# Three small moves in a decoder step on eight cores: VectorE takes four copies, a row sum goes earlier, the last norm is arranged anew

## The chip, the cores and the metric

The program runs on all 8 cores of one Trainium2 chip, each core with its own share of the tokens and all of the weights. The metric is the device time of the slowest core, in microseconds (us). A core has a matrix engine (TensorE, PE in the rows; its weight loads stand apart as PEld), a vector engine (VectorE, DVE), an activation engine (ScalarE, ACT), GpSimd (POOL) and a queue that issues transfers (SyncE, SP). They run side by side and meet at semaphores.

## What is computed

One layer of a hybrid decoder for 1024 prompt tokens and 8 requests of 4 new tokens. Cut to the parts that matter here:

```python
h = h + 0.5 * swiglu(rmsnorm(h, g_ff1), w1_gate, w1_up, w1_down)
z = rmsnorm(h, g_mix) @ w_in          # query latent, kv latent (rms, cached), rotary key, conv input
ckv = rmsnorm(z[kv], g_kv); kpe = rope(z[rotary], pos)
pr = softmax(where(causal, (q_nope.k_nope + q_pe.kpe) * SCALE, -1e30))     # 8 heads
att = pr @ v
c = silu(layernorm(conv(glu(z[conv]))))
h = h + concat(att, c) @ w_o
h = h + 0.5 * swiglu(rmsnorm(h, g_ff2), w2_gate, w2_up, w2_down)
h = h + sigmoid(rmsnorm(h, g_ple) @ w_pg + b_pg) * (p @ w_pp)
y = rmsnorm(h, g_final)
```

All data are float32.

## The kernel before

Each core computes the first feed-forward block and the key and value latents for all 1028 tokens, and everything behind them for its own 128 prompt tokens and 4 new ones (132 columns, `ME`). Activations lie transposed: 8 chunks of 128 features on the partitions, tokens along the free axis. The 1028 tokens are cut into row blocks of 368, 368 and 292 (`r` = 0, 1, 2). Each engine has its program written out by hand, in a fixed order, with a semaphore wait ahead of each step that needs another engine's result; so the order of the lines of one engine is the order in which it works, and whatever stands behind a waiting instruction waits too.

Three places matter here.

**The input projection.** TensorE makes a list of tiles (`D_ORDER`): for row block 0 the rotary key `("k", 0)` and the two latent chunks `("c0", 0)` and `("c1", 0)`, then `n1`, a matmul with ones that sums the squares of row block 1 over the partitions, then `("k", 1)`, `("c0", 1)`, `("c1", 1)`, then `n2`, the same for row block 2, and so on. The tiles take four banks in turn: a tile can start when the tile four places ahead of it has been taken out (`one_free`). VectorE takes them out in `latent_out`: for a rotary tile three instructions (`kpe`, `kpe_low`, and their sum), for a latent chunk one. Ahead of `n1` and `n2` VectorE must add the 8 chunks of squares down to one, in `norm_sum(r)`: three adds, of which the last writes `red`.

**The last heads of the attention.** For head `u` TensorE transposes the probabilities in two halves into banks 4 and 5 (`t_tile`, L933), ScalarE copies each half out into `PT` (`t_out`, L1406), and TensorE multiplies them with the values (`values`, L943). VectorE scales the result by the inverse sum (`values_out`, L2066). In the same stretch runs the layer norm of the convolution: ScalarE takes a square root (L1459), VectorE its reciprocal (L2091) and the scaling of `cacc` (L2093), and ScalarE the Silu (`conv_out`, L1431). The root, the exponential and Silu each need a table load of ScalarE ahead of them.

**The final stage.** The last gated addition goes chunk by chunk: VectorE scales, ScalarE takes the sigmoid (L1506), VectorE multiplies and adds to `h_me` (L2138). ScalarE squares each chunk (`into_norm`, L1481), TensorE sums the squares (L999), ScalarE takes the root (`me_root_`, L1485), VectorE the reciprocal (`me_recip`), and eight VectorE instructions (L2141) make `ng` = `h_me` x gain x reciprocal root, chunk by chunk. SyncE stores `ng` in two halves (L439), each as soon as its four chunks are there.

Of the kernel before, what the change touches and what calls it, by code (L numbers as in the profile page):

```python
# [11 lines left out]
P = 128  # L12
# [6 lines left out]
KC = D_MODEL // P  # L19
# [4 lines left out]
HEADS = 8  # L24
# [24 lines left out]
KH = KC // 2  # L49
# [24 lines left out]


NEG_MAX, EXP_SUM, INV_SUM, EPS_AT, SAMPLE, UNUSED = 0, HEADS, 2 * HEADS, 3 * HEADS, 3 * HEADS + 1, 3 * HEADS + 8
N_STAT = UNUSED + 3


DOWN = NRB * KC  # L80
# [16 lines left out]
B7_AT = {0: ("K21",), 1: ("O",), 2: ("K30",), 3: ("K31",), 4: ("W",)}  # L97
B7_AFTER = {1: ("OT",), 4: ("LS",), 5: ("LQ",)}
V_FIRST = 5
TN_EARLY, IN_FLIGHT, LANES = 6, 2, 4  # L100
CONV_BEFORE, CONV_AMID, CONV_PEAK, CONV_HEAD = 44, 14, 20, (10, 12, 12, 12)

# [82 lines left out]
def program(nc, xT, ffw, wkv_d, winq_d, winc_d, stream, qup_d, uk_d, uv_d, ukT_d, gains, kcs_d, qcs_d, ident_d,  # L185
# [110 lines left out]
    def sem(name):  # L296
# [42 lines left out]
    gate_scaled, gate_silu, ff_hid, h_ff = (sem(n) for n in ("gate_scaled", "gate_silu", "ff_hid", "h_ff"))  # L339
    pp_out, pg_scaled, pg_gate, pg_added, h_ple = (  # L340
        sem(n) for n in ("pp_out", "pg_scaled", "pg_gate", "pg_added", "h_ple"))
    y_ready, y_out, out_state = sem("y_ready"), sem("y_out"), sem("out_state")
    dve_step = sem("dve_step")

# [19 lines left out]
    def _(sp):  # L364
# [70 lines left out]
                sp.dma_start(pown[:, :, :], pown_d).then_inc(pown_in, 16)  # L435

        for x in range(2):
            sp.wait_ge(y_ready, KH * (x + 1))
            sp.dma_start(yT[:, KH * x:KH * (x + 1), :], ng[:, KH * x:KH * (x + 1), :]).then_inc(y_out, 16)  # L439
        sp.wait_ge(y_out, 2 * 16)  # L440

# [63 lines left out]
    def _(pe):  # L505
# [485 lines left out]
        def norm_me(n):  # L991

            if n == 0:
                pe.wait_ge(b7_free, len(B7_ORDER))
            for c in range(KC):
                pe.wait_ge(sq_me_ready, KC * n + c + 1)
                if n and c == 0:
                    pe.wait_ge(me_rstd, n)
                last = nc.tensor.matmul(ps[:, 7, 0:ME], ones[:, :], sq_me[:, c, :], start=(c == 0), stop=(c == KC - 1))  # L999
            last.then_inc(me_sum, 1)  # L1000
# [64 lines left out]
    def _(act):  # L1065
# [373 lines left out]
        for u in range(HEADS):  # L1439
            for x in range(2):  # L1440
                if u >= 2 and x == 0:

                    act.wait_ge(av_ready, u - 1)
                n = T_ORDER.index((u, x))
                t_out((u, x), PT[:, u % 2, 512 * x:512 * (x + 1)], ps[:, 4 + n % 2, :])
            for name in B7_AT.get(u, ()):
                b7_out(name)
            if u == 5:
                act.wait_ge(b7_free, B7_ORDER.index("LS") + 1)
                act.wait_ge(out_state, 4 * 16)  # L1450
                nc.scalar.activation(lnsq, cacc[:, :, :], ACT.Square).then_inc(ln_sq, 1)
            if u + 2 < HEADS:
                exponentials(u + 2)
            for name in B7_AFTER.get(u, ()):
                if name[0] != "L":
                    b7_out(name)
            if u == 5:
                act.wait_ge(b7_ready, B7_ORDER.index("LQ") + 1)
                nc.scalar.activation(ln_rstd[:, :], ps[:, 7, 0:UW], ACT.Sqrt, scale=1.0 / CONV_CH,  # L1459
                                     bias=stat[:, EPS_AT:EPS_AT + 1]).then_inc(b7_free, 1)  # L1460
            if u == 6:
                act.wait_ge(ln_scaled, 1)
                conv_out(0)
# [10 lines left out]
        def into_norm(c, g0, n):  # L1474

            if g0 is not None:
                nc.scalar.activation(ng[:, c, :], h_me[:, c, :], ACT.Copy, scale=gain[:, g0 + c:g0 + c + 1])\
                    .then_inc(ng_ready, 1)
            if n and c == 0:
                act.wait_ge(me_sum, n)  # L1480
            nc.scalar.activation(sq_me[:, c, :], h_me[:, c, :], ACT.Square).then_inc(sq_me_ready, 1)  # L1481
# [22 lines left out]
        for o in range(KC):  # L1504
# [3 lines left out]
            if o:  # L1508
                act.wait_ge(h_ple, o)
                into_norm(o - 1, None, 2)  # L1510
        act.wait_ge(h_ple, KC)
        into_norm(KC - 1, None, 2)
        me_root_(2)

    @block.vector
    def _(ve):
# [412 lines left out]


        ve.wait_ge(one_free, 4 + Y_OWN)
        latent_out("k", 0)
        norm_sum(1)
        latent_out("c0", 0)
        gain_low(1, 2, G_MIX)
        latent_out("c1", 0)
# [118 lines left out]
        def peak(u):  # L2055
            ve.wait_ge(s_ready, u + 1)
            nc.vector.reduce_max(stat[:, NEG_MAX + u:NEG_MAX + u + 1], psf[:, 1024 * (u % 2):1024 * (u % 2 + 1)], AX.X,
                                 negate=True).then_inc(s_max, 1)

        def values_out(u):  # L2060
            inv = stat[:, INV_SUM + u:INV_SUM + u + 1]
            ve.wait_ge(s_exp, u + 1)
            step.hit(nc.vector.reciprocal(inv, stat[:, EXP_SUM + u:EXP_SUM + u + 1]))
            step.sync()
            ve.wait_ge(av_ready, u + 1)
            nc.vector.tensor_scalar(attq[:, u * VH:(u + 1) * VH], ps[:, 6, u * VH:(u + 1) * VH], inv, None, ALU.mult)\  # L2066
                .then_inc(av_out, 1)
# [4 lines left out]
        for u in range(HEADS):  # L2072
# [4 lines left out]
            if u == 3:  # L2077
                assert not taps
                step.sync()
                nc.vector.memset(stat[:, UNUSED:UNUSED + 1], 0.0).then_inc(conv_done, 1)  # L2080
            values_out(u)
            if u == 4:

                ve.wait_ge(b7_ready, B7_ORDER.index("LS") + 1)
# [44 lines left out]
        for o in range(KC):  # L2129
# [6 lines left out]
            nc.vector.tensor_tensor(t, t, ppo[:, o, :], ALU.mult).then_inc(pg_added, 1)  # L2136
            ve.wait_ge(pg_added, o + 1)
            nc.vector.tensor_tensor(h_me[:, o, :], h_me[:, o, :], t, ALU.add).then_inc(h_ple, 1)  # L2138
        me_recip(2)
        for o in range(KC):  # L2140
            nc.vector.scalar_tensor_tensor(out=ng[:, o, :], in0=h_me[:, o, :], scalar=gain[:, G_FIN + o:G_FIN + o + 1],  # L2141
                                           in1=rstd_me[:, :], op0=ALU.mult, op1=ALU.mult).then_inc(y_ready, 1)

    ctx.close()

# [119 lines left out]
```

## Time and profile before

| | us |
|---|---|
| median of 3 runs | 1056.42 |
| lowest and highest of them | 1053.43, 1056.69 |
| the profiled execution | 1049.32 |
| its span, slowest core (core 2) | 1047.5 |
| spans of the 8 cores | 1044.4 to 1047.5 |

The span is the time from the first to the last instruction of a core; the profiled execution took 1.8 us more than that. It was 7.1 us shorter than the median of the runs, so times of the trace are used for differences only. In rows of the trace the first number is the start in us from the beginning of the span, the second the length, and what stands in brackets at the end is how long the engine had been idle before and which instruction of which engine ended that.

### The profile page before, as it was taken

What the parts mean: (1) busy time and instruction counts of PE and PEld (TensorE: products, weight loads), DVE (VectorE), ACT (ScalarE), POOL (GpSimd) and SP (SyncE); (2) the same over time, 40 slices, a digit from 0 to 9 for tenths busy, and PEclk for the clock granted to TensorE, in tenths of its full rate; (3) what the DMA queues carried; (4) which work ended last, traced back from release to release, by engine and by line L of the source; (5) the groups of instructions that cost most, each with busy time, mean ns of one, the idle gap of its engine ahead of it and who ended that gap; (6) DMA issues with size and microseconds to landing.
All of it is one profiled execution on the core that took longest, in us unless ns stands there. A gap on an engine that the chain in (4) does not pass through costs nothing.

```text
span 1047.5 us, 16517 instructions; the slowest of 8 cores (1044.4 to 1047.5 us)
## 1 busy us (share of the span) xinstructions
PE 1025.4 (98%) x6803; PEld 979.8 (94%) x6803; DVE 661.5 (63%) x1244; ACT 352.6 (34%) x656; POOL 57.1 (5%) x53
## 2 busy tenths in 40 slices
PE   6999999999999999999999999999999999999997
PEld 5999999999999999999999999999895468999997
DVE  4798667676767767677666676768969763101014
ACT  6652241412424133241322414236445346200014
POOL 0000000000000000000000000002237500000000
PEclk9999999999999999999999999999999999999999
DMA  8302121111212012120221211111841233999970
GB/s 201 88 14 67 42 81 31 52 41 41 81 32 66 25 53 69 41 71 15 58 60 41 82 31 50 42 42 67 266 146 50 86 132 121 295 292 293 293 228 22
DMA packets 38943, 99.75 MB, mean 95 GB/s; under 512 B 4818, under 2 KB 8546, under 8 KB 37939
## 3 DMA queue, kind: packets, MB, share of 16 engines
q1 hardware_dynamic: 35924, 92.30, 29.7%
q0 software_dynamic: 1712, 4.80, 1.6%
q10 hardware_dynamic: 1232, 1.60, 0.6%
q8 instruction: 54, 0.88, 0.3%
q14 instruction: 21, 0.17, 0.1%
HBM read 97.86 MB, written 0.82 MB: 94 GB/s over the span
## 4 chain that ended last, share of the span: by engine, by line
PE 90%; DVE 5%; DMA 2%; ACT 1%; issue 1%; ACTq 0%; SPq 0%; DVEq 0%
PE ps L509 21%; PE ps L510 21%; PE ps L508 21%; PE ps L1008 8%; PE ps L699 5%; PE ps L1018 4%; DMA h<-in_xT 2%; PE ps L1057 1%; PE ps L974 1%; PE ps L905 1%; PE ps L943 1%; PE ps L833 1%; DVE n_lo L1546 1%; PE ps L860 1%; DVE h L1671 1%
## 5 line engine op out<-in xcount | busy, mean ns | idle before, releaser
L508 PE MATMUL ps<-n_hi,blo 128*128 128x292 f32 (+1 forms) x656 | 207.6, 316 | 10.4 <-DVE n_lo L1812 8.2
L509 PE MATMUL ps<-n_lo,bhi 128*128 128x292 f32 (+1 forms) x656 | 206.0, 314 | 0.0
L510 PE MATMUL ps<-n_hi,bhi 128*128 128x292 f32 (+1 forms) x656 | 206.0, 314 | 0.0
L509 PE MATMUL ps<-L,bhi 128*128 128x368 f32 (+1 forms) x528 | 168.7, 319 | 0.0
L510 PE MATMUL ps<-H,bhi 128*128 128x368 f32 (+1 forms) x528 | 168.7, 319 | 0.0
L508 PE MATMUL ps<-H,blo 128*128 128x368 f32 (+1 forms) x528 | 167.7, 318 | 0.5 <-issue 0.5
L1663 DVE SCALAR_TENSOR_TENSOR h<-ps,h 128x368 f32<-128x368 f32 (+1 forms) x240 | 118.6, 512 | 48.5 <-PE ps L510 48.5
L508 PEld LDWEIGHTS ps<-n_hi,blo 128*128 128x128 f32 x656 | 124.1, 189 | 11.4 <-issue 8.5
L1105 ACT ACTIVATE bhi<-raw 128x512 fp32r<-128x512 f32 x132 | 82.2, 625 | 153.0 <-PE ps L510 150.2
L509 PEld LDWEIGHTS ps<-n_lo,bhi 128*128 128x128 f32 x656 | 124.4, 190 | 0.3
L510 PEld LDWEIGHTS ps<-n_hi,bhi 128*128 128x128 f32 x656 | 124.5, 190 | 0.0
L1583 DVE TENSOR_TENSOR blo<-raw,bhi 128x512 fp32r<-128x512 f32 x132 | 88.8, 687 | 46.4 <-ACT bhi L1105 45.3
L508 PE MATMUL ps<-xh_T,blo 128*128 128x368 f32 x320 | 105.9, 331 | 0.6 <-DVE blo L1583 0.6
L1111 ACT ACTIVATE bhi<-bsum 128x512 fp32r<-128x512 f32 x60 | 37.0, 632 | 204.3 <-DVE s L1607 97.1
L510 PE MATMUL ps<-xh_T,bhi 128*128 128x368 f32 x320 | 105.8, 331 | 0.0
L509 PE MATMUL ps<-xl_T,bhi 128*128 128x368 f32 x320 | 105.5, 330 | 0.0
L508 PEld LDWEIGHTS ps<-H,blo 128*128 128x128 f32 x528 | 99.6, 189 | 0.9 <-DVE U L1652 0.7
L509 PEld LDWEIGHTS ps<-L,bhi 128*128 128x128 f32 x528 | 99.0, 188 | 0.1
L510 PEld LDWEIGHTS ps<-H,bhi 128*128 128x128 f32 x528 | 99.0, 188 | 0.0
L508 PEld LDWEIGHTS ps<-xh_T,blo 128*128 128x128 f32 x320 | 60.0, 188 | 1.0 <-DVE blo L1583 0.9
L509 PEld LDWEIGHTS ps<-xl_T,bhi 128*128 128x128 f32 x320 | 60.2, 188 | 0.0
L510 PEld LDWEIGHTS ps<-xh_T,bhi 128*128 128x128 f32 x320 | 60.0, 188 | 0.0
(253 smaller groups left out, 1440.8 us busy)
## 6 DMA issues: line engine op xcount, KB each, us to landing
raw<-in_ffw SPq DMA_DIRECT2D x132, 256.0 KB, 2.8
winc<-in_stream SPq DMA_DIRECT2D x48, 512.0 KB, 5.6
ring_z<-in_stream SPq DMA_DIRECT2D x36, 512.0 KB, 5.8
winc<-in_winc SPq DMA_DIRECT2D x4, 1024.0 KB, 16.9
winq<-in_winq SPq DMA_DIRECT2D x1, 1536.0 KB, 8.6
h<-in_xT ACTq DMA_DIRECT2D x4, 368.0 KB, 7.3
h<-in_xT SPq DMA_DIRECT2D x4, 368.0 KB, 7.1
h<-in_xT SPq DMA_DIRECT2D x1, 1168.0 KB, 16.9
```

The costliest lines, as they stand in the source:

```text
L508: nc.tensor.matmul(out, w_l, x_h, start=first, stop=False, skip_group_check=onto)
L509: nc.tensor.matmul(out, w_h, x_l, start=False, stop=False, skip_group_check=onto)
L510: return nc.tensor.matmul(out, w_h, x_h, start=False, stop=last, skip_group_check=onto)
L699: last = nc.tensor.matmul(out, w(c), x(c), start=(c == 0), stop=(c == chunks - 1))
L833: last = nc.tensor.matmul(ps[0:TH, b, :], qabs[:, x, :], tT[:, 4 * b:4 * (b + 1), x, :], start=(x == 0), stop=(x == C96 - 1))
L860: nc.tensor.matmul(out, PT2[:, pg, :], tN[:, pg, :], start=(pg == 0), stop=False)
L1008: last = nc.tensor.matmul(ps[:, 2 * (kind == "up") + g % 2, x * ME:(x + 1) * ME], w[:, c * P:(c + 1) * P], ng[:, c, :], start=(c == 0), st ...
L1018: last = nc.tensor.matmul(ps[:, 4 + o // 3, (o % 3) * ME:(o % 3 + 1) * ME], w[:, o * P:(o + 1) * P], hid[:, g % 2, x, :], start=(g == 0 an ...
L1105: nc.scalar.activation(bhi[(a.slot + k) % BLKS][:, :], half_raw[x], ACT.Copy).then_inc(blk_hi, 1)
L1111: nc.scalar.activation(bhi[w][:, :], s4[:, :] if k == 6 else bsum[w][:, :], ACT.Copy).then_inc(blk_hi, 1)
L1583: nc.vector.tensor_tensor(blo[w][:, :], src, bhi[w][:, :].bitcast(f32), ALU.subtract).then_inc(blk_ready, 1)
L1663: nc.vector.scalar_tensor_tensor(out=h[:, o, rows(r)], in0=bank(4 + y % 4, r), scalar=0.5, in1=h[:, o, rows(r)], op0=ALU.mult, op1=ALU.add ...
```

## The change

It has three parts.

1. VectorE runs `norm_sum(1)` ahead of `latent_out("k", 0)` instead of behind it.
2. For heads 6 and 7 (`LATE_HEAD` and up) ScalarE no longer copies the transposed probabilities. VectorE does, in a new function `late_copies(u + 1)`, called behind `values_out(u)` for `u` = 5 and 6.
3. In the final stage ScalarE multiplies chunks 0 to 6 by the final gain in the loop, into `ppo`, whose values have been used by then. For chunk 7 VectorE makes both the square (with a semaphore of its own, `sq_last`) and the product with the gain. ScalarE starts a small root on one column ahead of the last one (`root_ahead(2)`), which brings the table load with it. The eight last instructions become two, each over four chunks, that multiply `ppo` by the reciprocal root read four times over.

```diff
+LATE_HEAD = HEADS - 2
...
-            sp.wait_ge(y_ready, KH * (x + 1))
+            sp.wait_ge(y_ready, x + 1)
...
             for c in range(KC):
-                pe.wait_ge(sq_me_ready, KC * n + c + 1)
+                if n == 2 and c == KC - 1:
+                    pe.wait_ge(sq_last, 1)
+                else:
+                    pe.wait_ge(sq_me_ready, KC * n + c + 1)
...
                     act.wait_ge(av_ready, u - 1)
+                if u >= LATE_HEAD:
+                    continue
                 n = T_ORDER.index((u, x))
                 t_out((u, x), PT[:, u % 2, 512 * x:512 * (x + 1)], ps[:, 4 + n % 2, :])
...
+            if n == 2:
+                nc.scalar.activation(ppo[:, c, :], h_me[:, c, :], ACT.Copy, scale=gain[:, G_FIN + c:G_FIN + c + 1])\
+                    .then_inc(fin_ready, 1)
...
-        act.wait_ge(h_ple, KC)
-        into_norm(KC - 1, None, 2)
+        root_ahead(2)
         me_root_(2)
...
+        norm_sum(1)
         latent_out("k", 0)
-        norm_sum(1)
...
+        def late_copies(u):
+
+            for x in range(2):
+                n = T_ORDER.index((u, x))
+                ve.wait_ge(t_ready, n + 1)
+                nc.vector.tensor_copy(PT[:, u % 2, 512 * x:512 * (x + 1)], ps[:, 4 + n % 2, :]).then_inc(t_done, 1)
+
...
             values_out(u)
+            if LATE_HEAD <= u + 1 < HEADS:
+                late_copies(u + 1)
...
+        ve.wait_ge(h_ple, KC)
+        nc.vector.tensor_tensor(sq_me[:, KC - 1, :], h_me[:, KC - 1, :], h_me[:, KC - 1, :], ALU.mult).then_inc(sq_last, 1)
+        nc.vector.tensor_scalar(ppo[:, KC - 1, :], h_me[:, KC - 1, :], gain[:, G_FIN + KC - 1:G_FIN + KC], None, ALU.mult)\
+            .then_inc(fin_ready, 1)
         me_recip(2)
-        for o in range(KC):
-            nc.vector.scalar_tensor_tensor(out=ng[:, o, :], in0=h_me[:, o, :], scalar=gain[:, G_FIN + o:G_FIN + o + 1],
-                                           in1=rstd_me[:, :], op0=ALU.mult, op1=ALU.mult).then_inc(y_ready, 1)
+        for x in range(2):
+            c = slice(KH * x, KH * (x + 1))
+            ve.wait_ge(fin_ready, KC)
+            nc.vector.tensor_tensor(ng[:, c, :], ppo[:, c, :],
+                                    rstd_me[:, :].rearrange("p (a n) -> p a n", a=1).broadcast_to([P, KH, ME]), ALU.mult)\
+                .then_inc(y_ready, 1)
```

On VectorE, in the input projection, before (`kpe` and `kpe_low` take out the rotary tile of row block 0; `sq` and `red` are `norm_sum(1)`; `ckv` takes out a latent chunk):

```order
L1870 TENSOR_TENSOR kpe<-ps,rstd_early 32x368
L1872 TENSOR_TENSOR kpe_low<-ps,rstd_early 32x368
L1875 TENSOR_TENSOR kpe<-kpe,kpe_low 32x368
L1529 TENSOR_TENSOR sq<-sq 128x1472
L1531 TENSOR_TENSOR sq<-sq 128x736
L1535 TENSOR_TENSOR red<-sq 128x368
L1878 TENSOR_TENSOR ckv<-ps,rstd_early 128x368
```

The same place with the change (line numbers shift by a few lines):

```order
L1538 TENSOR_TENSOR sq<-sq 128x1472
L1540 TENSOR_TENSOR sq<-sq 128x736
L1544 TENSOR_TENSOR red<-sq 128x368
L1879 TENSOR_TENSOR kpe<-ps,rstd_early 32x368
L1881 TENSOR_TENSOR kpe_low<-ps,rstd_early 32x368
L1884 TENSOR_TENSOR kpe<-kpe,kpe_low 32x368
L1887 TENSOR_TENSOR ckv<-ps,rstd_early 128x368
```

The two groups of three have changed places; the chunk behind them stands where it stood.

On VectorE, from the output of head 5 (the first `attq` row) to that of head 7, with the change:

```order
L2082 TENSOR_SCALAR attq<-ps,stat 128x64
L2074 COPY PT<-ps 128x512 x2
L2109 RECIPROCAL ln_rstd<-ln_rstd 128x162
L2111 TENSOR_TENSOR cacc<-cacc,ln_rstd 128x648
L2079 RECIPROCAL stat<-stat 128x1
L2082 TENSOR_SCALAR attq<-ps,stat 128x64
L2074 COPY PT<-ps 128x512 x2
L2079 RECIPROCAL stat<-stat 128x1
L2082 TENSOR_SCALAR attq<-ps,stat 128x64
```

The four `COPY` rows are new and nothing else moved: those of head 6 stand ahead of the layer norm's reciprocal and scaling, those of head 7 behind the output of head 6.

On ScalarE, the last instructions before the change:

```order
L1506 ACTIVATE gs<-gs,gain 128x132
L1481 ACTIVATE sq_me<-h_me 128x132 x2
L1485 ACT_TABLE_LOAD
L1485 ACTIVATE rstd_me<-ps,stat 128x132
L2144 UNCONDITIONAL_BRANCH
```

and with it:

```order
L1516 ACTIVATE gs<-gs,gain 128x132
L1487 ACTIVATE ppo<-h_me,gain 128x132
L1491 ACTIVATE sq_me<-h_me 128x132
L1477 ACT_TABLE_LOAD
L1477 ACTIVATE stat<-stat 128x1
L1495 ACTIVATE rstd_me<-ps,stat 128x132
L2169 UNCONDITIONAL_BRANCH
```

The square of chunk 7 is gone from ScalarE, the product of chunk 6 with the gain has come in, and the table load now stands behind the square of chunk 6.

## Rows read from the trace of the kernel before

**Rows 1.** The page: busy time of each engine, and the chain by engine.

```profile
PE 1025.4 (98%) x6803; PEld 979.8 (94%) x6803; DVE 661.5 (63%) x1244; ACT 352.6 (34%) x656; POOL 57.1 (5%) x53
...
PE 90%; DVE 5%; DMA 2%; ACT 1%; issue 1%; ACTq 0%; SPq 0%; DVEq 0%
```

**Rows 2.** Busy us of each engine by stretch, then granted clock, DMA share, GB/s.

```profile
741.00:753.00 12.00, 11.63 (x67) 10.64 (x68) 11.77 (x19) 3.58 (x3) 2.05 (x2) 1.00 0.99 328
875.00:884.00 9.00, 7.57 (x66) 7.15 (x65) 2.71 (x6) 8.04 (x17) 0.00 (x0) 1.00 0.28 109
898.00:1020.00 122.00, 122.00 (x1087) 122.00 (x1086) 16.66 (x38) 9.43 (x22) 0.00 (x0) 1.00 0.94 286
```

**Rows 3.** Timeline of VectorE, input projection.

```profile
736.53 0.52 DVE L1870 TENSOR_TENSOR kpe<-ps,rstd_early 32x368 f32<-32x368 f32 x1
...
738.11 1.67 DVE L1529 TENSOR_TENSOR sq<-sq 128x1472 f32<-128x1472 f32 x1
...
740.78 0.54 DVE L1535 TENSOR_TENSOR red<-sq 128x368 f32<-128x368 f32 x1
...
751.98 0.46 DVE L1535 TENSOR_TENSOR red<-sq 128x292 f32<-128x292 f32 x1
```

**Rows 4.** TensorE there: one row of the timeline, two pieces of the chain.

```profile
741.37 0.89 PE L516 MATMUL ps<-red,ones 128*128 128x368 f32 x2 [0.86 <-DVE red L1535]
...
742.26 0.17 PE ps L723
...
753.00 0.49 PE ps L516 x2
```

**Rows 5.** Timeline of heads 6 and 7: TensorE, then ScalarE, then VectorE.

```profile
875.54 1.04 PE L933 MATMUL ps<-ident,pr 128*128 128x128 f32 x8
877.61 1.97 PE L943 MATMUL ps<-V,PT 128*128 128x64 f32 x16 [1.03 <-ACT PT L1406]
880.86 1.97 PE L943 MATMUL ps<-V,PT 128*128 128x64 f32 x16 [0.40 <-ACT PT L1406]
...
876.87 1.08 ACT L1406 ACTIVATE PT<-ps 128x512 f32<-128x512 f32 x2
877.97 1.28 ACT L1431 ACT_TABLE_LOAD   x1
880.12 1.08 ACT L1406 ACTIVATE PT<-ps 128x512 f32<-128x512 f32 x2
884.26 0.60 ACT L1406 ACTIVATE mix<-ps 128x512 f32<-128x512 f32 x1 [1.07 <-PE ps L928]
...
877.01 1.17 DVE L2091 RECIPROCAL ln_rstd<-ln_rstd 128x162 f32<-128x162 f32 x1 [2.06 <-ACT ln_rstd L1459]
878.21 0.83 DVE L2093 TENSOR_TENSOR cacc<-cacc,ln_rstd 128x648 f32<-128x648 f32 x1
879.69 0.28 DVE L2066 TENSOR_SCALAR attq<-ps,stat 128x64 f32<-128x64 f32 x1 [0.57 <-PE ps L943]
```

**Rows 6.** Timeline of the final stage: ScalarE, VectorE, SyncE.

```profile
1031.77 0.41 ACT L1506 ACTIVATE gs<-gs,gain 128x132 f32<-128x132 f32 x1 [0.69 <-DVE gs L2133]
...
1039.65 0.31 ACT L1481 ACTIVATE sq_me<-h_me 128x132 f32<-128x132 f32 x1 [0.49 <-DVE h_me L2138]
1039.98 1.28 ACT L1485 ACT_TABLE_LOAD   x1
1041.27 0.37 ACT L1485 ACTIVATE rstd_me<-ps,stat 128x132 f32<-128x132 f32 x1
...
1042.69 2.22 DVE L2141 SCALAR_TENSOR_TENSOR ng<-h_me,gain,rstd_me 128x132 f32<-128x132 f32 x8
...
1043.88 1.41 SPq L439 DMA_DIRECT2D out_yT<-ng  x2
```

**Rows 7.** Groups of VectorE instructions: busy us, mean ns of one.

```profile
L2057 DVE TENSOR_REDUCE stat<-ps 128x1 f32<-128x1024 f32 x8 | 9.8, 1225 | 13.8 <-PE ps L907 13.8
...
L2141 DVE SCALAR_TENSOR_TENSOR ng<-h_me,gain,rstd_me 128x132 f32<-128x132 f32 x8 | 2.2, 352 | 0.0
```

More of the change, by code:

```diff
@@ L76 @@
 NEG_MAX, EXP_SUM, INV_SUM, EPS_AT, SAMPLE, UNUSED = 0, HEADS, 2 * HEADS, 3 * HEADS, 3 * HEADS + 1, 3 * HEADS + 8
-N_STAT = UNUSED + 3
+N_STAT = UNUSED + 4
 DOWN = NRB * KC
@@ L341, in program @@
         sem(n) for n in ("pp_out", "pg_scaled", "pg_gate", "pg_added", "h_ple"))
+    fin_ready, sq_last = sem("fin_ready"), sem("sq_last")
     y_ready, y_out, out_state = sem("y_ready"), sem("y_out"), sem("out_state")
```

## The prediction, as it was recorded

> **What bounds the kernel now.** I read the page first: TensorE is busy for 1025.4 of 1047.5 us, and 90% of the chain that ended last runs through it [rows 1]. So an edit on VectorE or ScalarE can only shorten the places where TensorE stands still for them, and the end, where no TensorE work is left. I then asked for the busy time by stretch, to size these places: TensorE lacks 0.37 us of 12 in the stretch around `n1`, 1.43 us of 9 in the stretch of heads 6 and 7, and nothing in the 122 us from 898 to 1020 [rows 2]. That last row matters twice: a start that is earlier at 884 is kept to the end, since from there on TensorE works through without a gap; and its clock reads 1.00 in all three stretches, so no change of clock is in play. The timelines then show who is late at each place. The whole change can touch 0.86 us at `n1`, 1.43 us at the last heads, and the chain behind the last TensorE product, from the last sum in `h_me` (1039.6) to the end.
>
> **Part 1, the row sum.** VectorE's two groups of three take 738.11 - 736.53 = 1.58 us (rotary tile) and 740.78 + 0.54 - 738.11 = 3.21 us (`norm_sum(1)`) [rows 3]. TensorE waits 0.86 us for `red` and starts `n1` at 741.37 [rows 4]. With the order turned round, `red` is there 1.58 us earlier, at 739.74, before TensorE reaches `n1` (741.37 - 0.86 = 740.51). So this wait goes, all 0.86 us of it. Two things are late next.
>
> First the rotary tile `("k", 1)`: it takes the bank of `("k", 0)`, which VectorE now clears at 741.32 plus the usual step, 0.05 us (red ends 741.32, TensorE starts 741.37). Before, that tile's first matmul took over at 742.26 [rows 4]; now it can at about 741.5, with 0.1 to 0.2 us of wait in front of it. TensorE is then some 0.75 us ahead.
>
> Second, and this decides: `n2`. VectorE's work between the two sums is the same and in the same place, and there is no slack in it: 11.77 us busy of 12 [rows 2]. Its second `red` therefore still ends at 751.98 + 0.46 = 752.44 [rows 3]. TensorE came to the pair of `n2` at 753.00 before, just behind it [rows 4], and would now come at 752.25. It waits, and starts at 752.49. A pair that starts after a wait took 0.89 us at `n1`; in an unbroken stream `n2` took 0.49 with 292 columns [rows 4], which makes 0.62 for the 368 of `n1`, so starting after a wait costs 0.27 more. The pair then ends at 752.49 + 0.49 + 0.27 = 753.25 instead of 753.49. So 0.24 us are kept of 0.86; behind `n2` the chain runs through TensorE again. I take **0.25 us**, with 0.1 and 0.75 (all that `("k", 1)` leaves) as ends.
>
> **Part 2, the copies.** No row shows VectorE copying 128x512 out of a bank. It reads banks in two forms near by: 128x64 in 0.28 us [rows 5] and 128x1024 in 1.225 us [rows 7]. On a line between them 512 columns take 0.28 + 448 x 0.945 / 960 = 0.72 us. The ends are 0.36 (two columns at a time) and 1.225 (the larger row itself, above which nothing is in sight). Instructions of VectorE that follow one another without a wait overlap by (8 x 0.352 - 2.22) / 7 = 0.085 us [rows 6, 7], so the second of a pair starts 0.63 us behind the first. ScalarE's copy takes 0.60 [rows 5].
>
> The Trainium skill speaks against this part: "VectorE: DVE Perf Modes", section "The TRN2 errata", gives a copy from PSUM 120 + 512 cycles at 0.96 GHz on VectorE and 172 + 512 at 1.2 GHz on ScalarE, which I work out as estimates of 0.66 and 0.57 us, so each copy gets longer by the move. The row of ScalarE (0.60) agrees within 0.03. With 0.66 in place of 0.72 the tail below would gain 0.33 instead of 0.15, and the whole 1.68 us.
>
> What matters is when the copier is free. Head 6: its transposes start at 875.54 and the first half of them is through after half of 1.04 us [rows 5]. ScalarE, busy with a table load for the root, came only at 876.87. VectorE is idle then (2.06 us before 877.01) and can start at about 876.2. Its new waits for the transposes stand ahead of the layer norm, but what they wait for is there before the norm could begin at 877.01. From a copy's start to TensorE's start were 877.61 - 876.87 = 0.74 us, 0.14 beyond the copy; so TensorE starts head 6 at 876.2 + 0.72 + 0.14 = 877.06, 0.55 us earlier.
>
> Head 7 decides what is kept, and there VectorE is in its own way. Behind the two copies (876.2, 876.83, free at 877.46) stand the reciprocal and scaling of the layer norm, which ran from 877.01; they move by 0.45 and end at 879.04 + 0.45 = 879.49 instead of 879.04. Then come the inverse sum (about 0.16), `attq` of head 6 (at 879.65, where 879.69 before), and the first copy of head 7 at 879.85, done at 880.57. TensorE starts at 880.71 where it started at 880.86 [rows 5]: **0.15 us** kept. The work behind the copies on ScalarE does not stand in the way: its table load for Silu moves from 877.97 to about 877.0, its Silu waits for the scaling until 879.5 instead of 879.26, then runs through without the two copies (1.08 us less), and is done earlier than before. Per 0.1 us that a copy takes more, TensorE starts head 7 0.3 us later (two copies ahead of the layer norm, one behind it): the gain ends at a copy of 0.77. The end at 1.225 gives 0.15 - 3 x 0.505 = -1.37, the end at 0.36 gives +0.95 (the layer norm then is not delayed at all, and the one copy counts once on its own).
>
> **Part 3, the end.** In the loop ScalarE gets one more instruction per chunk, of the size of the sigmoid beside it (0.41 us or less); it idles 0.69 us there each time [rows 6], so the loop keeps its pace; without this cover it would cost up to 0.41 per chunk. The last square starts at the same moment on either engine, since both wait for the same sum in `h_me`. The table load started at 1039.98 behind that square and held the root back to 1041.27. Now it stands behind the square of chunk 6, which ended at 1039.65 - 0.49 = 1039.16 and moves by the new product, about 0.3: load from 1039.46 to 1040.74, then the small root, of which no row is in the group (at most the 0.37 of the large one; I take 0.2), then the true root at about 1040.95. The sum it waits for is there by then: the square ends at 1039.96 and the pair of `n1`, nearly three times as wide, took 0.89. Gain 0.3 (0.15 to 0.5).
>
> Behind the root the reciprocal keeps its 1041.27 to 1042.69. The eight instructions took 2.22 us. The two that replace them have 528 columns each; the same form with 648 columns took 0.83 [rows 5], so 0.83 - 120 x 0.00098 = 0.71, and the pair 0.63 + 0.71 = 1.34. Gain 0.88. The product and square of chunk 7 (two short instructions) run while ScalarE and TensorE make the root. The two stores now follow 0.63 us behind each other, where they were 1044.91 - 1043.88 = 1.03 apart; if they hinder each other that costs up to 0.4, and I take 0.1. SyncE has nothing else behind the stores, and GpSimd is idle here as in the last heads. Together 0.3 + 0.88 - 0.1 = **1.1 us** (0.7 to 1.4).
>
> **Sum.** 0.25 + 0.15 + 1.1 = 1.5 us, 0.14% of the kernel. The profiled execution would go from 1049.32 to 1047.8 us. Its time lies 7.1 us below the median of the runs; taking the difference to the median, 1056.42 - 1.5 = **1054.9 us**.
>
> **Rivals.**
> - The copy runs at two columns a cycle (0.36 us): part 2 gains 0.95, the sum is 2.3, 1054.1 us. Against it: no read of a bank in these rows goes below about 0.98 ns per column. The Trainium skill ("VectorE: DVE Perf Modes", "Why PSUM operands drop a tier") also has float32 from PSUM at the single rate.
> - The wait at `n1` is gained in full (0.75 instead of 0.25): 2.0, 1054.4 us. Against it: VectorE without slack up to the second `red`.
> - VectorE becomes the bound of the last heads: at 1.225 us a copy the tail loses 1.37, and the sum is -0.02, 1056.4 us. For it: VectorE then holds both the copies and the layer norm in one queue; against it: the 128x64 row.
> - Slower than before: the same place with a copy of more than 1.22 us, from where the loss passes the 1.35 us of parts 1 and 3. At 1.44 us, twice my price, the tail loses 2.0, and the kernel takes 1057.1 us. Slower by 0.3% would need 2.3 us a copy.
>
> **How the numbers follow.** Chances: forecast 0.62, fast copy 0.10, `n1` in full 0.10, VectorE as the bound 0.10, slower 0.08. About 0.3%, 3.2 us, is what a measurement of this kernel can tell from no change. No case leaves that band by its sum alone, and all gains together (0.75 + 0.95 + 1.4 = 3.1) just miss it; but the three runs shown spread over 3.26 us, so a true 1.5 to 3 us can be read as more than 0.3%. I give faster 0.14, same 0.80, slower 0.06. Range: the lowest run shown less 2.3 (the fast copy) gives 1051.1, the highest run with the slower rival's 0.65 gives 1057.3; I say 1051.0 to 1057.3. The likeliest case alone, with the ends of its terms (0.8 to 2.5, part 2 between 0 and 0.35), is 1053.9 to 1055.6 against the median.
>
> **What would show it.** In the trace after: no wait of TensorE at the first L516 row, and instead a short one ahead of `("k", 1)` and one of 0.2 to 0.5 us at `n2`, with VectorE still busy throughout; the first `COPY` at about 0.7 us near 0.7 us behind the start of head 6's transposes; TensorE's wait ahead of `values` about 0.5 us for head 6 and 0.8 for head 7 (1.03 and 0.40 before); the last root starting straight behind the small one; two 128x528 rows of 0.7 us; the second store issued about 1.2 us sooner after the last L1057 product. I am wrong on part 2 if a copy is not between 0.6 and 0.8 us, or if the layer norm does not follow straight behind the copies of head 6; on part 1 if TensorE does not wait at `n2`; on part 3 if the last root starts more than 0.5 us away from the end of the table load, or if the time from the second store's issue to the end of the span (1047.5 - 1044.9 = 2.6 before) grows by more than 0.3.

## The result, and the profile after

The five executions of the changed kernel's first series have a median of 1050.11 us, against 1056.42 before. In two of the five (1096.05 and 1121.9 us) one half of the chip ran at a lower clock; such executions are in none of the ratios and medians that follow, and only the cores of their other half are counted. The other three took 1047.55 to 1050.11; the ratio is 0.994, with a 95% interval of 0.9913 to 0.9967, and 0.994 of 1056.42 is 6.3 us less as well. Forecast were 1054.9 us and a gain of 1.5; measured were 6.3. The two profiled executions do not show that: 1049.32 us before, 1047.71 after, a gain of 1.6. So the same change is worth 1.6 us in one pair of numbers and 6.3 in the other, and this is what the experiments had to explain.

First the profile of the changed kernel, place by place. The page: TensorE's busy row and the chain by engine.

```profile
PE 1026.0 (98%) x6803; PEld 978.9 (94%) x6803; DVE 663.7 (63%) x1244; ACT 352.6 (34%) x659; POOL 54.9 (5%) x53
...
PE 89%; DVE 6%; DMA 2%; ACT 2%; issue 1%; SPq 0%; ACTq 0%; DVEq 0%
```

Nothing has moved between the engines against [rows 1]. The same three stretches as before (busy us of PE, PEld, DVE, ACT, POOL, then granted clock, DMA share, GB/s):

```profile
741.00:753.00 12.00, 11.84 (x73) 10.95 (x71) 10.72 (x18) 1.55 (x3) 2.69 (x3) 1.00 0.75 236
875.00:884.00 9.00, 7.71 (x64) 6.98 (x63) 5.10 (x10) 5.45 (x12) 0.00 (x0) 1.00 0.27 85
898.00:1020.00 122.00, 122.00 (x1087) 122.00 (x1087) 16.62 (x37) 9.52 (x23) 0.00 (x0) 1.00 0.94 283
```

Against [rows 2], TensorE still lacks 1.29 us of 9 at the last heads: the copies have moved (VectorE 2.71 to 5.10, ScalarE 8.04 to 5.45), the gaps have hardly shrunk. The core shown now (core 7) comes to `n1` 3.1 us and to the values of head 6 1.2 us sooner in its span than core 2 did before, and cores differ by that much in one execution; so times are compared as distances below.

Part 1, the timeline of VectorE and then of TensorE at the input projection:

```profile
737.12 0.54 DVE L1544 TENSOR_TENSOR red<-sq 128x368 f32<-128x368 f32 x1
737.57 0.52 DVE L1879 TENSOR_TENSOR kpe<-ps,rstd_early 32x368 f32<-32x368 f32 x1
...
749.88 0.46 DVE L1544 TENSOR_TENSOR red<-sq 128x292 f32<-128x292 f32 x1
...
738.25 0.78 PE L518 MATMUL ps<-red,ones 128*128 128x368 f32 x2
739.28 0.38 PE L725 MATMUL ps<-n_hi,wk_both 128*64 128x368 f32 x1 [0.25 <-DVE kpe L1884]
750.40 0.76 PE L518 MATMUL ps<-red,ones 128*128 128x292 f32 x2 [0.16 <-DVE red L1544]
```

The wait of 0.86 us in [rows 4] is gone. In its place stand 0.25 us ahead of the rotary tile and 0.16 at `n2`, which starts 0.06 us behind its `red` (forecast were 0.05 behind it, and a wait of 0.2 to 0.5).

Part 2, the timeline of VectorE, ScalarE and TensorE at heads 6 and 7:

```profile
875.56 1.29 DVE L2074 COPY PT<-ps 128x512 f32<-128x512 f32 x2 [1.24 <-PE ps L935]
876.76 1.16 DVE L2109 RECIPROCAL ln_rstd<-ln_rstd 128x162 f32<-128x162 f32 x1
877.95 0.83 DVE L2111 TENSOR_TENSOR cacc<-cacc,ln_rstd 128x648 f32<-128x648 f32 x1
...
878.87 1.28 ACT L1436 ACT_TABLE_LOAD   x1 [2.51 <-DVE cacc L2111]
880.16 2.77 ACT L1436 ACTIVATE mix<-cacc,gain 128x128 f32<-128x128 f32 x8
...
876.39 1.97 PE L945 MATMUL ps<-V,PT 128*128 128x64 f32 x16 [0.44 <-DVE PT L2074]
879.92 1.97 PE L945 MATMUL ps<-V,PT 128*128 128x64 f32 x16 [0.68 <-DVE PT L2074]
882.98 0.49 PE L976 MATMUL ps<-mix,winc 128*128 128x132 f32 x2 [0.17 <-ACT mix L1436]
883.31 0.60 PE L930 MATMUL ps<-ident,attq 128*128 128x128 f32 x4
```

Head 6 waits 0.44 us where it waited 1.03 [rows 5], head 7 0.68 where it waited 0.40. New is the wait ahead of 882.98: the first output projection comes up with the Silus and goes on at their pace (the row holds 0.17 us of that; the table below has it in full). Their table load, which stood free at 877.97 in [rows 5], now starts 0.09 us behind the end of the layer norm's scaling (877.95 + 0.83 = 878.78), after 2.51 us of idleness.

Part 3, the timeline of the final stage, ScalarE, VectorE and SyncE:

```profile
1031.46 0.40 ACT L1516 ACTIVATE gs<-gs,gain 128x132 f32<-128x132 f32 x1 [0.40 <-DVE gs L2151]
...
1039.16 1.28 ACT L1477 ACT_TABLE_LOAD   x1
1040.46 0.20 ACT L1477 ACTIVATE stat<-stat 128x1 f32<-128x1 f32 x1
1040.57 0.35 ACT L1495 ACTIVATE rstd_me<-ps,stat 128x132 f32<-128x132 f32 x1
...
1041.96 1.33 DVE L2165 TENSOR_TENSOR ng<-ppo,rstd_me 128x528 f32<-128x528 f32 x2
...
1042.70 0.96 SPq L441 DMA_DIRECT2D out_yT<-ng  x2
```

Two instructions take 1.33 us where eight took 2.22 [rows 6]; the root follows the small one at once; ScalarE's idle time in the loop is 0.40 instead of 0.69, and the loop keeps its pace.

All eight cores execute the same 6803 matmuls, so I cut each core's time at chosen matmuls and took the medians over the cores, profiled execution before against after. The first stretch begins with the sum of squares of row block 0:

| stretch (ends with the start of) | before | after | difference |
|---|---|---|---|
| `n1` | 19.25 | 18.33 | -0.92 |
| `("k", 1)`, `n2`, first latent sum | 14.08 | 14.87 | +0.79 |
| values of head 5 | 117.17 | 117.11 | -0.06 |
| values of head 6 | 5.00 | 4.41 | -0.59 |
| values of head 7 | 3.25 | 3.53 | +0.28 |
| transposes of `attq` behind the first output projection | 2.77 | 3.40 | +0.63 |
| from there to the last row sum | 154.4 | 154.4 | 0.00 |
| last row sum, first store, second store, end | 9.42 | 8.19 | -1.23 |

The sum is -1.1 us, and every later execution at full clock gave the same differences within 0.2. This is what the change does to a core in which nothing else happens.

### The profile page after: what moved, and what is told of

It reads as the page before. It is cut to its first block, busy times and chain, and to the rows that moved or that the text cites. A ratio compares the mean times of both kernels' runs of the same rounds, so it can differ in the third digit from the quotient of the medians.

```text
span 1045.9 us, 16519 instructions; the slowest of 8 cores (1043.0 to 1045.9 us)
## 1 busy us (share of the span) xinstructions
PE 1026.0 (98%) x6803; PEld 978.9 (94%) x6803; DVE 663.7 (63%) x1244; ACT 352.6 (34%) x659; POOL 54.9 (5%) x53
## 4 chain that ended last, share of the span: by engine, by line
PE 89%; DVE 6%; DMA 2%; ACT 2%; issue 1%; SPq 0%; ACTq 0%; DVEq 0%
PE ps L511 21%; PE ps L512 21%; PE ps L510 21%; PE ps L1013 8%; PE ps L701 5%; PE ps L1023 4%; DMA h<-in_xT 2%; PE ps L1062 1%; PE ps L907 1%; PE ps L976 1%; DVE n_lo L1555 1%; PE ps L945 1%; PE ps L835 1%; PE ps L862 1%; DVE h L1680 1%
```

## The experiments

A core's span is read from every run, with its mean granted clock of TensorE. In most cores that mean is 0.997 to 1.000; I say that a core has **a fall** if it is 0.99 to 0.9945.

**The pair again.** No edit; the kernel before beside itself, and the changed kernel three times.

> The kernel before, unchanged, timed against itself. Theory A (the change is worth about 1 us by its three places, and the other 5 of the 6.3 us between the two medians belong to the executions of that series and not to the change): ratio 1.000 with an interval of at least 0.2% to either side, single runs spread over 3 us or more, and the spread lies in the span of the slowest core, in the stretch ahead of the first row sum or in one core alone. Theory B (the change itself is worth 6 us in timed executions, though the two profiled ones differ by 1.6): runs of this kernel stay at 1053 to 1057 and those of the changed one at 1047 to 1050 again. By both the profile repeats the waits of before: 0.86 us ahead of the row sum of block 1, 1.03 and 0.40 ahead of the values of heads 6 and 7.

> The changed kernel, unchanged. Theory A: 0.999 of before (1.0 us), with an interval that reaches to 1.000 or close to it. Theory B: 0.994 again, 6 us. By stretches of the trace (median over the cores, against before) both expect: up to the end of the second row sum -0.15 us, heads 6 and 7 with the first tile of the output projection +0.3, from the last square to the end -1.2.

> The changed kernel, nothing else done. Theory A (the change is worth what the stretches of the two first traces add up to, about 1.0 us, and the 6.3 us of the first series come from single cores that stalled in the kernel before): at equal granted clock the median core span is 0.8 to 1.5 us below that of the kernel before, ratio 0.9985 to 0.9992 where all cores have one clock. Theory B (the change saves 6 us that one execution did not show): ratio 0.992 to 0.996 again wherever cores run at full clock, and their median core span 4 us or more below that of before.

> The changed kernel, for comparison on the same chip: ratio 0.995 to 0.998 at full clock, core spans 1.0 us below before in the median, at most one core in thirty at a mean clock of 0.9945 or less. If this chip too takes all cores to the lower level for the attention's second half, ratio 0.9985 to 1.0005, and the two runs ahead tell nothing.

Before beside before: 1.0001 (0.9991 to 1.0011). The changed kernel in the same series: 1.0002 (0.9988 to 1.0015); on the next two chips 0.9969 (0.9942 to 0.9997) and 0.9979 (0.9954 to 1.0005). The chip of this first repeat granted most of its cores a lower clock in the attention's second half, in both kernels (last section), so its 1.0002 says nothing of the others. On those, the cores without any fall (mean clock above 0.9965) have a median span of 1045.8 and 1045.8 us before, 1044.8 and 1044.6 after: 1.0 and 1.2 us, as the stretches say. So theory A holds for a core, and theory B falls for a core. For the ratio these two series do not decide: 1.0 us would make 0.9990, both ratios lie below that, but both intervals reach over it. Only the first series (up to 0.9967) lies below it as a whole.

**One part at a time.** Parts 1 and 3 together, part 2 alone, part 1 alone, part 3 alone. The edits are pieces of the change:

```diff
 # parts 1 and 3
-LATE_HEAD = HEADS - 2
+LATE_HEAD = HEADS
 # part 1 alone, on the kernel before
-        latent_out("k", 0)
         norm_sum(1)
+        latent_out("k", 0)
```

> The changed kernel with the copies of heads 6 and 7 back on ScalarE. By the stretches, part 2 costs 0.3 us: this should be 0.3 us shorter than the changed kernel and 1.4 us shorter than before (ratio 0.9987), with the waits of before at heads 6 and 7 (1.03 and 0.40) and none ahead of the last chunk of the first output tile. If part 2 were a gain, as I had it (0.15 us), it would be that much longer than the changed kernel. Theory B with part 2 as its source: 1053 us or more, as before.

> Of the change only part 2: VectorE copies the transposed probabilities of heads 6 and 7. Theory A: 0.2 to 0.4 us slower than the kernel before in the stretch from head 6 to the second half of the output projection, core spans at full clock 0.1 to 0.5 us above those of before, the times within 0.3%. Theory of the prediction (part 2 gains 0.15 us): the stretch and the spans 0.1 to 0.2 us below before. Theory B: if the 6 us lie in part 2, 4 us or more below before.

> Of the change only part 1, the half sum of the last columns ahead of the rotary rows. The stretches of the changed kernel put it at -0.15 to -0.25 us for each core, theory of the prediction -0.25. Theory C: cores over 1048 us at full clock stay as frequent as in the kernel before (about one in four). Theory D': if the late starts depend on how the input stage is ordered, they fall to one in fourteen here too.

> Of the change only part 3, the short final stage. The stretches put it at -1.15 to -1.25 us for each core (last square sum -0.02, first store -0.85, second store -0.45, end +0.09), the prediction at -1.1. Theories C and D: cores over 1048 us stay as frequent as in the kernel before, one in four, but if the excess lies in the final stage (a clock that falls there) they fall to one in fourteen.

Parts 1 and 3 together, on the chip with the lower clock: 0.998 (0.9964 to 0.9996); by stretches 1.5 us shorter than before (1.4 expected), but at the last heads only 0.07 shorter than the changed kernel, where 0.3 was expected. Part 2 alone 0.9989 (0.9957 to 1.002), part 1 alone 1.0000 (0.9978 to 1.0022), part 3 alone 1.0001 (0.9972 to 1.003). By stretches part 1 gave -0.2 us, part 3 -1.23, part 2 +0.32: as theory A had it, and against the prediction's -0.15 for part 2. But the spans held something else:

| kernel | cores | with a fall | median span of those above 0.9965, us |
|---|---|---|---|
| before (three series) | 855 | 86 | 1045.8 |
| part 1 alone | 76 | 9 | 1045.4 |
| part 3 alone | 76 | 8 | 1044.4 |
| part 2 alone | 90 | 0 | 1046.3 |
| changed (two series) | 180 | 3 | 1044.7 |

Three cores with a lower mean are not in the table: one of the kernel before (0.986), and two of part 2 alone (0.971 and 0.969, spans of 1062.1 and 1061.0 us), of which there is no trace. One core in ten has a fall, unless part 2 is in. Part 2 lengthens a core that has none, and makes the falls go. The intervals of the ratios, some 0.25% to each side, are too wide to show it for a single part; the counts of cores are not.

**Where the fall is.** The kernel before, unchanged, for more traces.

> The kernel before, for its trace: of its core spans at full clock about one in four lies 4 to 5 us above the rest, with a mean granted clock of 0.991 to 0.996 instead of 0.998; of the changed kernel's and of part 2 alone only one in fourteen. The question is where in the program such a core loses them. Theory C (the wait that part 2 shortens, between the values of head 5 and head 6, lets the granted clock fall): a core with a span over 1048.5 shows the level of 0.5 for 7 to 14 us from about 875 to 890 us on. Theory D (the late starts of VectorE at the last input projections of the convolution): it shows the 0.5 at about 790 us, as the core of 1053.1 us did. If it lies elsewhere, both fall.

> The same as the run ahead, for more cores: theory C expects the clock's fall at 875 to 890 us in the slower cores, theory D at about 790 us.

The ratios were 1.0003 (0.9979 to 1.0026) and 1.0008 (0.9983 to 1.0033). The long cores of these two traces (1053.6, 1050.3 and 1049.6 us) had lost their time at 780 to 800 us, which is theory D; theory C was not seen in them. It was seen in the trace of part 1 alone, whose attention is that of the kernel before. Its cores:

```profile
core 0: 1044.6 us, clock 0.999
...
core 3: 1050.5 us, clock 0.993
core 4: 1049.6 us, clock 0.993
...
core 6: 1048.8 us, clock 0.993
```

Its core 3 by stretch, and its TensorE there (columns as above):

```profile
868.00:878.00 10.00, 8.97 (x67) 7.71 (x66) 4.48 (x7) 7.27 (x13) 0.00 (x0) 1.00 0.51 185
878.00:888.00 10.00, 10.00 (x47) 9.64 (x47) 0.64 (x3) 5.53 (x12) 0.00 (x0) 0.50 0.00 0
```

```profile
876.24 1.97 PE L943 MATMUL ps<-V,PT 128*128 128x64 f32 x16 [1.03 <-ACT PT L1406]
878.05 1.88 PE L933 MATMUL ps<-ident,pr 128*128 128x128 f32 x8
```

Core 0 of the same execution, with the same wait of 1.02 us but no fall:

```profile
878.00:888.00 10.00, 10.00 (x89) 10.00 (x90) 1.45 (x5) 6.20 (x17) 0.00 (x0) 1.00 0.17 55
```

TensorE waits 1.03 us ahead of head 6, works for 1.8 us, and then the granted clock is 0.50 (1.2 instead of 2.4 GHz) for about 10 us: 47 matmuls where core 0 makes 89. The eight transposes take 1.88 us instead of 1.04. From the values of head 6 to the first gate core 3 loses 0.42 + 1.63 + 0.91 + 0.41 + 1.11 = 4.5 us. In cores 4 and 6 it is the same place. Core 5 of part 3 alone has a shorter fall behind the same wait of 1.03 us: 0.50 from 880 to 884 us, and 2.8 us lost. Its mean clock of 0.996 lies above the mark, so the counts hold the long falls of this kind only. Theory C holds for these cores, theory D for the cores that start late at 790 us; there are two kinds of falls. Of the 40 cores traced at full clock with the attention of before, these four show the first kind; of the 48 with part 2 none does, while the second kind is in both. So it is the first that part 2 takes away.

**The wait or the engine.** In the changed kernel VectorE makes the first copy of one head twice, so that TensorE waits longer there while VectorE still copies.

```diff
                 ve.wait_ge(t_ready, n + 1)
+                if u == AGAIN_HEAD and x == 0:
+                    step.hit(nc.vector.tensor_copy(PT[:, u % 2, 0:512], ps[:, 4 + n % 2, :]))
+                    step.sync()
                 nc.vector.tensor_copy(PT[:, u % 2, 512 * x:512 * (x + 1)], ps[:, 4 + n % 2, :]).then_inc(t_done, 1)
```

> The changed kernel, in which VectorE makes the first of head 6's two copies twice, so that TensorE waits as long ahead of head 6's values as in the kernel before (about 1.1 to 1.3 us, not 0.44). Theory C (the long wait there lets the granted clock fall to 0.5 right behind it in some cores, and the change's 6 us are those falls): stretches of undisturbed cores 0.6 to 0.9 us longer, and cores with a mean clock of 0.9945 or less again about one in ten (they are 4 in 268 with part 2, 71 in 744 without it), so that the median of the executions goes up by 2 to 4 us over the changed kernel's and comes within 0.3% of the kernel before. Rival E (what keeps the clock is that VectorE copies and ScalarE does not, whatever TensorE waits): the clocks stay as in the changed kernel, at most one core in thirty at 0.9945 or less, and the median goes up by 0.6 to 0.9 us alone.

> The same with head 7's first copy made twice: the wait of 0.68 us ahead of head 7's values becomes 1.3 to 1.5 us, that of head 6 stays 0.44. Theory C, if any wait of a microsecond in this stretch does it: falls of the clock in one core of ten again, some 3 us later than in the kernel before. If it is the place ahead of head 6 with what lies before it: clocks as in the changed kernel, core spans 0.2 to 0.9 us longer.

Head 6 twice: 15 of 84 cores with a fall, ratio 0.9995 (0.9974 to 1.0017). Head 7 twice: 1 of 92, ratio 0.9992 (0.9966 to 1.0018). The changed kernel beside them: 1 of 88. Core 5 of the run with head 6 twice, TensorE and the stretch behind:

```profile
875.26 2.03 PE L946 MATMUL ps<-V,PT 128*128 128x64 f32 x16 [1.16 <-DVE PT L2078]
877.08 1.91 PE L936 MATMUL ps<-ident,pr 128*128 128x128 f32 x8
```

```profile
877.00:887.00 10.00, 9.98 (x48) 9.61 (x47) 2.75 (x7) 5.61 (x11) 0.00 (x0) 0.50 0.00 1
```

and core 0 of the run with head 7 twice:

```profile
879.36 1.97 PE L946 MATMUL ps<-V,PT 128*128 128x64 f32 x16 [1.40 <-DVE PT L2078]
```

So it is the wait, not the engine that copies: rival E falls. And it is the wait at this place: 1.40 us at head 7 brings hardly any long fall (two of the eight traced cores show a short one, near 880 and 884 us, that costs 1.7 us). With head 6 twice the stretch grew by 0.73 us, within the expected 0.6 to 0.9, but the median of the executions moved less than the expected 2 to 4 us: 1050.7 against 1049.6 for the changed kernel in its series. With head 7 twice the stretch grew by only 0.10, since the projection then no longer waits for the Silus; the median span of the cores above 0.9965 was yet 0.9 us longer (1045.5 against 1044.6), and the median of the executions no longer at all (1049.3). That is open.

**The other fall.** GpSimd's gathers of the transposed cache rows start later.

```diff
-        pool.wait_ge(one_ready, y_of(("c1", 2)) + 1)
+        pool.wait_ge(one_ready, y_of(("a", 3)) + 1)
         for pg in range(N_PAGES):
```

> The changed kernel with GpSimd's gathers of the transposed cache rows begun some 15 us later, behind the last input projection of the convolution. It asks what makes VectorE start 3.8 to 4.7 us behind the recorded end of the matmul it waits for (0.04 elsewhere) in single cores, just where these gathers fly. If the gathers make it: no core shows a start later than 0.5 us at the last two input projections of the convolution, and odd cores at full clock lose their 4 to 6 us against the even core beside them. If not: the late starts and the odd cores' excess stay. Either way the first scores of the sample heads wait for the gathers, which adds up to 15 us to every core, so that its time as such says nothing.

1.011 (1.006 to 1.016), as its new wait makes it. VectorE started late in no core at the last two input projections. But in the other kernels only about one core in eight loses time there, so eight cores without one prove nothing; and the new waits brought falls of their own at 811 and 835 us. Inconclusive.

**Without the Silu wait.** The changed kernel, in which ScalarE skips heads 6 and 7 ahead of the wait that their copies had.

```diff
             for x in range(2):
+                if u >= LATE_HEAD:
+                    continue
                 if u >= 2 and x == 0:
...
                     act.wait_ge(av_ready, u - 1)
-                if u >= LATE_HEAD:
-                    continue
```

> The changed kernel, but ScalarE skips heads 6 and 7 ahead of their wait for av_ready instead of behind it, so that the skipped copies leave no wait behind. Theory: those left-over waits crowd the first Silu, whose wait for the scaling then stands on the table load ahead of it; without them the load starts at once behind the root, about 1.9 us earlier, the Silus end 1.28 us earlier, and TensorE's wait of 0.63 us in the first output tile goes: 0.6 us shorter than the changed kernel in that stretch, 0.3 us shorter than before, the whole 1.6 us below before (ratio 0.9985). Rival: the load waits for the scaling for another reason, and the stretch stays as it is in the changed kernel.

> The changed kernel, in which the probabilities' copies of heads 6 and 7 are skipped ahead of their wait, so that ScalarE's first Silu carries no wait of a copy it does not make. Theory A (part 2 loses 0.32 us because the table load for Silu stands behind the layer-norm scaling, and the output projection then waits for the Silus): from head 6 to the second half of the output projection 0.5 to 0.7 us less than in the changed kernel at full clock, the load at about 877 us with no wait ahead, and the core spans 0.4 to 0.7 us below the changed kernel's at full clock; at the lower clock nothing, where the output projection is longer than the Silus. Rival (the copies by VectorE themselves cost it, by the layer norm's reciprocal that they push back): the load moves but the stretch and the spans stay as in the changed kernel, within 0.2 us.

> The version that keeps the table load for Silu ahead of the layer norm's scaling: 0.5 to 0.7 us below the changed kernel in the median of the core spans, with its rare falls of the clock; of the medians of the executions, which the slowest of eight cores sets, it is 0 to 1.5 us below.

At the lower clock it gained nothing, where 0.6 us was expected at first: the load had moved ahead of the scaling, but from the values of head 5 to the transposes of `attq` its trace has 12.15 us, as the changed kernel has there. Its few executions make no ratio. At full clock the ratios were 0.9963 (0.9942 to 0.9984) and 0.9964 (0.9945 to 0.9983) against before. Its ScalarE and TensorE, core 0 of the second run:

```profile
875.02 1.28 ACT L1436 ACT_TABLE_LOAD   x1
877.47 2.77 ACT L1436 ACTIVATE mix<-cacc,gain 128x128 f32<-128x128 f32 x8 [1.17 <-DVE cacc L2111]
...
880.38 1.12 PE L976 MATMUL ps<-mix,winc 128*128 128x132 f32 x8
881.34 0.60 PE L930 MATMUL ps<-ident,attq 128*128 128x128 f32 x4
```

The load stands free again, the projection runs through, and the stretch behind it is back at 0.96 us from 1.58. The cores' median is 1044.1 and 1044.2, 0.7 and 0.4 below the changed kernel's; 4 of 182 cores had a fall, and the two that were traced lay at 790 us. In the trace of the changed kernel the first Silu carries the wait that the skipped copies left behind (`av_ready`), and the wait for the scaling stands on the table load ahead of it; without the left-over wait the Silu waits for the scaling itself and the load for nothing. This version is the best of the study, though its ratio cannot be told from the changed kernel's.

## Why the prediction missed

**The step that failed** is in the first part: "its clock reads 1.00 in all three stretches, so no change of clock is in play". That was read from one core of one execution, and it was an execution without a fall. With one core in ten falling, 1 - 0.9^8 = 57% of all executions of eight cores hold at least one; 53 of 99 executions of the kernel before did, and have a median of 1052.8 us against 1050.9 for the other 46. The 17 in which every core stayed above 0.9965 have 1048.5: that is the kind to which the profiled 1049.32 belongs. Part 2 was sized by its wait of 1.03 us alone; what hangs on the wait is a half clock that cost 4.5 us in each of three traced cores, and the core with it then mostly ends last. For the first series itself I have no clocks of the kernel before, so that its 1052 to 1057 us are such executions is inferred from the later series.

The Trainium skill has such a mechanism, in "TensorE: Matmul & The Clock Gate", section "HAM oscillation — how this bites in real kernels": a wait between groups of matmuls throttles the array, and the next group starts cold. The traces of part 1 alone and of the doubled copy agree in the order of things (0.50 behind the wait), but not in the size. In the example of the Trainium skill's page the waits are about 3 to 5 us and every group pays; here single waits of 1.03 and 1.16 us do it, in one core of ten and one of six. It would have been a rival to weigh: a wait shortened by 0.6 us can be worth more than 0.6 us.

It is not the whole of the 6.3 us. Over the later series, the median of the executions went from 1052.07 (99) to 1049.0 us (21), 3.1 us: 1.0 from the core without a fall, the rest by way of the falls as far as the counts go. How much the falls are worth is not shown. The executions without a fall by the mark above also differ by more than 1.0 us (1050.9 and 1048.8), of which the shorter falls can be a part; and bringing the falls back by the doubled copy moved the median by 1.1 us, of which 0.7 is the longer stretch. The other half of the 6.3 lies in the first series, and only luck explains it so far, of few executions or of their chip: the kernel before had 1056.42 there and 1052.07 later, and the three series of this pair at full clock gave 0.994, 0.9969 and 0.9979. And taking the sum against the median instead of against the profiled execution's own kind of run carried the 7.1 us between them into the forecast as if they were fixed.

**Part 1** was right in its mechanism and slightly too large: -0.13 us by the two stretches of the table, -0.2 in the run with part 1 alone; 0.25 forecast. The pair of `n2` started 0.06 us behind `red` and took 0.76 where I had 0.76.

**Part 2, the copies.** A copy took 0.68 us (0.72 taken, spacing 0.60 for 0.63). The Trainium skill's figure ("VectorE: DVE Perf Modes", "The TRN2 errata"), an estimate of 0.66, was the nearer. Head 6 started 0.59 us earlier (0.55), head 7 0.31 (0.15).

**Part 2, the table load.** The step "its table load for Silu moves from 877.97 to about 877.0 ... and is done earlier than before" was wrong. I took it that a load runs as soon as the instruction ahead is done; which instruction carries a wait had changed. The load took 1.28 us in either place, the Silus started 1.4 us behind the end of the scaling (880.16 - 878.78), and the projection paid 0.63 us. In a core without a fall part 2 is a loss of 0.32 us, not a gain of 0.15, and this is most of what parts the measured 1.1 us of such a core from the sum of 1.5.

**Part 3** was right: -1.23 for -1.1. The pair took 1.33 (1.34); the root came 0.4 earlier (0.3) and the last stretch grew by 0.09 (0.1).

The rivals "fast copy", "`n1` in full" and "VectorE becomes the bound" are excluded by these rows. The slower rival too: for it a copy would have to take over 1.22 us.

## What to carry to other kernels

A wait of TensorE is not worth its length alone: ask what the clock does behind it, in all cores and in several executions, before pricing an edit there; a mean clock of 0.993 beside 0.998 is the mark. When the time of the slowest core is the measure, an event of one core in ten decides more than half of the executions; read the spread of the timed runs as a finding, not as noise to be added to the forecast. And when an instruction is skipped, look where its waits go.

## What the runs showed of the hardware

The fall of the clock depends on something the rows do not show: core 0 and core 3 of one execution had the same wait within 0.01 us, and only one fell. Why head 7's wait of 1.40 us brings only short falls, and head 6's of 1.16 long ones, is open too.

In about one core of eight, most often an odd one, an engine that takes out TensorE's results between 785 and 800 us starts late. Often it is VectorE at the last input projections of the convolution. Core 3 of the kernel before in its first repeat, where the matmuls ended at 783.37 and 785.58 by their records:

```profile
787.18 0.33 DVE L1913 TENSOR_TENSOR cacc<-ps,rstd_last 128x162 f32<-128x162 f32 x1 [3.61 <-remote]
790.24 0.32 DVE L1920 TENSOR_TENSOR cacc<-cacc,ps 128x162 f32<-128x162 f32 x1 [2.73 <-remote]
```

That is 3.8 and 4.7 us behind, where the other cores start 0.04 behind. In others it is ScalarE a few us later: in core 0 of the third run without the Silu wait it stood idle for 6.39 us, until 796.27. TensorE then stands still, its clock reads 0.50 for some 7 us, and the core loses up to 8 us (in one core 12). It comes with and without the change; its cause was not found.

The chip of the first repeats granted most cores 0.81 of the clock from about 822 to 984 us, in all kernels alike, some 25 us each. Core 0 of the changed kernel there:

```profile
840.00:900.00 60.00, 59.30 (x342) 44.23 (x342) 27.13 (x72) 23.94 (x46) 0.00 (x0) 0.81 0.32 103
...
990.00:1020.00 30.00, 30.00 (x269) 30.00 (x269) 3.15 (x8) 0.85 (x2) 0.00 (x0) 1.00 0.94 287
```

At that clock TensorE comes to the first output projection 2.1 us behind the start of the Silus (1.6 at full clock) and does not wait for them, so their late table load costs nothing: the stretch behind the values of head 7 is 3.31 us in both kernels.
